# A hybrid Mamba/Conformer layer on eight cores: Z strips, the Conformer's norm, the FFN's norm by column tiles and an FFN in three parts

**Profile.** The page is one execution under the profiler, slowest core; times in us unless marked ns, Lnnn a source line. Parts: engine busy times, 40 slices in busy tenths (PEclk is TensorE's granted clock), DMA queues, the critical chain, the costliest instruction groups (busy, mean ns, idle before and its releaser), DMA issues.

```text
span 2628.9 us, 41418 instructions; the slowest of 8 cores (2611.0 to 2628.9 us)
## 1 busy us (share of the span) xinstructions
PE 2404.1 (91%) x15844; PEld 1496.8 (57%) x15844; DVE 1254.5 (48%) x1657; ACT 837.6 (32%) x1560; POOL 668.3 (25%) x780
## 2 busy tenths in 40 slices
PE   5899989999999999878699987999999999999992
PEld 3576555556655556544356654666656666665661
DVE  3687445555455555457733336444421144444115
ACT  3665445222222222145510002444410044443110
POOL 0000001654546545365311210111101111110330
PEclk9999999999999999999899998999999999999996
DMA  9553473443343433313244543444434544443446
GB/s 208 127 106 58 60 111 72 90 102 68 88 83 77 101 70 88 68 25 54 43 96 102 111 94 52 72 74 73 74 57 67 83 77 72 73 75 54 72 70 136
DMA packets 111778, 215.85 MB, mean 82 GB/s; under 512 B 26144, under 2 KB 56992, under 8 KB 111520
## 3 DMA queue, kind: packets, MB, share of 16 engines
q0 software_dynamic: 42192, 136.02, 32.1%
q1 hardware_dynamic: 69392, 77.18, 11.3%
HBM read 319.53 MB, written 33.04 MB: 134 GB/s over the span
## 4 chain that ended last, share of the span: by engine, by line
PE 82%; DVE 8%; issue 3%; ACT 2%; DMA 2%; POOL 0%; SPq 0%; DVEq 0%; ACTq 0%; POOLq 0%
PE pb L441 54%; PE pb L661 9%; PE pb L747 6%; PE pb L753 6%; DVE arena L1320 1%; PE pb L601 1%; DMA o_x<-work 1%; DVE arena L1383 1%; DVE arena L1352 1%; PE pb L598 1%; DVE arena L1299 1%; DVE work L1137 1%; PE pb L634 1%; PE pb L638 1%; PE pb L588 1%
## 5 line engine op out<-in xcount | busy, mean ns | idle before, releaser
L441 PE MATMUL pb<-arena,wsl 128*128 128x363 bf16 (+5 forms) x10080 | 1622.1, 323 | 98.3 <-ACT work L987 36.2
L441 PEld LDWEIGHTS pb<-arena,wsl 128*128 128x128 bf16 x10080 | 991.7, 99 | 705.3 <-issue 145.4
L1137 DVE SCALAR_TENSOR_TENSOR work<-work,prm_s 128x1120 f32<-128x1120 bf16 (+2 forms) x304 | 416.2, 1370 | 475.6 <-ACT work L1046 337.0
L661 PE MATMUL pb<-arena,work 128*128 128x342 bf16 (+1 forms) x1984 | 249.3, 284 | 5.5 <-DVE work L1249 5.5
L661 PEld LDWEIGHTS pb<-arena,work 128*128 128x128 bf16 x1984 | 163.1, 98 | 85.8 <-issue 11.9
L1035 ACT CAST work<-pb 128x364 bf16<-128x364 f32 (+1 forms) x172 | 79.7, 465 | 351.0 <-PE pb L441 311.9
L753 PE MATMUL pb<-arena,wsl 128*128 128x363 bf16 (+1 forms) x1008 | 174.2, 322 | 10.4 <-DVE arena L1368 10.4
L1401 POOL DMA_DIRECT2D wsl<-w_up x86 | 45.5, 529 | 533.6 <-PE pb L441 515.0
L747 PE MATMUL pb<-arena,wsl 128*128 128x363 bf16 (+1 forms) x1056 | 180.5, 320 | 0.4 <-DMA wsl<-w_down 0.3
L1375 DVE TENSOR_TENSOR arena<-arena,pb 128x363 f32<-128x363 f32 (+1 forms) x96 | 51.2, 533 | 271.5 <-PE pb L753 271.5
L747 PEld LDWEIGHTS pb<-arena,wsl 128*128 128x128 bf16 x1056 | 103.8, 99 | 62.4 <-issue 3.4
(11 more groups left out here) (204 smaller groups left out, 2257.3 us busy)
## 6 DMA issues: line engine op xcount, KB each, us to landing
wsl<-w_in POOLq DMA_DIRECT2D x92, 512.0 KB, 7.4
wsl<-w_up POOLq DMA_DIRECT2D x86, 512.0 KB, 5.6
wsl<-w_down POOLq DMA_DIRECT2D x48, 352.0 KB, 4.4
work<-st_ssm SPq DMA_DIRECT2D x64, 256.0 KB, 2.9
o_sssm<-work SPq DMA_DIRECT2D x64, 256.0 KB, 2.4
wsl<-w_out POOLq DMA_DIRECT2D x32, 512.0 KB, 7.4
arena<-xT SPq DMA_DIRECT2D x20, 448.0 KB, 6.4
arena<-xT SPq DMA_DIRECT2D x16, 545.0 KB, 4.7
```

The costliest lines, as they stand in the source:

```text
L441: x = pe.matmul(pb[bank][:, 0:n], lhsT=w[:, k, :], rhs=rhs(k), start=(first and k == 0), stop=(last and k == nk - 1))
L661: x = pe.matmul(out, lhsT=diag[:, i, :], rhs=rhs, start=(i == 0), stop=(i == 30))
L1137: x = dve.scalar_tensor_tensor(out=dst[:, 0:n], in0=src[:, i:i + n], scalar=w[:, i:i + 1], in1=dst[:, 0:n], op0=ALU.mult, op1=ALU.add)
```

**Old kernel.**

- median of 3 runs: 2632.2 us (2625.62 to 2672.32)
- profiled execution, time: 2629.96 us
- profiled execution, span of the slowest core: 2628.9 us
- spans of the 8 cores: 2611.0 to 2628.9 us
- PE busy: 2404.1 us (91%)
- DVE, ACT, POOL busy: 1254.5 (48%), 837.6 (32%), 668.3 us (25%)
- chain that ended last: PE 82%, DVE 8%, issue 3%, ACT 2%, DMA 2%
- mean granted TensorE clock, 8 cores: 0.961 to 0.966

**Task.**

```python
def mixer(h, ...):
    proj = h @ w_in
    z, xbc, dt, cf_a, cf_g = jnp.split(proj, [s1, s2, s3, s4], axis=-1)
    ...
    y = rmsnorm(y.reshape(b, l, SSD_WIDTH) * jax.nn.silu(z), ssd_norm_w)
    u = cf_a * jax.nn.sigmoid(cf_g)
    u, cf_buf = causal_dwconv(u, cf_buf0, cf_conv_w, cf_conv_b)
    u = jax.nn.silu(layernorm(u, cf_ln_w, cf_ln_b))
    out = jnp.concatenate([y.astype(h.dtype), u], axis=-1) @ w_out
    return out, ssm, ssd_buf, cf_buf

def conv_ffn(h, buf0, w_up, conv_w, conv_b, w_down):
    u = h @ w_up
    u, buf = causal_dwconv(u, buf0, conv_w, conv_b)
    g, v = jnp.split(u, [FFN_DIM], axis=-1)
    return (jax.nn.silu(g) * v) @ w_down, buf
...
x = x + mixer(rmsnorm(x, norm_mix_w), ...)
x = x + conv_ffn(rmsnorm(x, norm_ffn_w), ...)
y = rmsnorm(x, norm_final_w)
```

**Modification.**

- Z stage: Silu of z goes to two buffers in turn; the square, the scaled copy and the norm's work of a strip are put between the evictions of the next strip's tiles. The sum of the Conformer's values is taken by 48 bf16 matmuls with ones after strip 1, instead of 16 adds on GpSimd. LayerNorm's squares are spread over strips 0 to 4, its statistics come after strip 5, it is applied in strips 7 to 14. The roots become Ln and Exp(-0.5 ...) on ScalarE, here and in the other norms, and the reciprocals go.
- Output projection: the first strip runs its three Conformer tiles first, then the SSD half.
- FFN norm: by column tile; the first two "up" pairs run tile by tile, so that tile 0 of four strips goes before tile 1 is needed.
- FFN: parts of 22, 14 and 7 strips. In the first two the halves of "down" strips 0 and 1 are ordered so that the last gated strip is needed later. The third keeps all its "down" weights in SBUF (16 loads, issued during its "up" strips) and goes by column tiles of 416, 416 and 256 over all 16 strips; sums, results and output of a tile stand within the next tile's matmuls, and the last tile's squares are summed by 16 bf16 matmuls.
- The pre-convolution buffers of the FFN are four instead of two.

```diff
-FHALF = ((0, KH), (KH, NKF))
+FPARTS = ((0, KH), (KH, 36), (36, NKF))
+GV0 = (0, 0, 14)
+LT = ((0, 416), (416, 416), (832, 256))
+NL = NKF - 36
...
-        UNITS.append(("down", _o, _k0, 11))
-        UNITS.append(("down", _o, _k0 + 11, _k1 - _k0 - 11))
+    if _p < 2:
+        for _o in range(NK):
+            UNITS.append(("down", _o, _k0, (_k1 - _k0) // 2))
...
+    mean = RE.take(NV)
+    rstdc = RE.take(NV)
+    lsq = [RE.take(NV)]
...
+    zs = [RW.take(NW)]
...
+    lnt = [RW.take(NV), RF.take(NV)]
+    lsq.append(RW.take(NV))
+    zs.append(RF.take(NW))
...
+    pre_f = [RW.take(FPRE, BF16) for _ in range(4)]
...
+    sq5 = [sgl, acc_f[1]]
...
+            if i == 1:
+                for t, (c0, n) in enumerate(VT):
+                    take(4 + t, dve_wrote, ("lnm", t))
+                    for k in range(NK):
+                        E.wait_ge(act_wrote, ("cc", k, 3))
+                        x = pe.matmul(pb[4 + t][:, 0:n], lhsT=ones_b[:], rhs=mixcf[:, k, c0:c0 + n], start=(k == 0), stop=(k == NK - 1))
+                    x.then_inc(*mm_done.post(("lns", t)))
+            if i == 5:
...
+                    pe.matmul(pb[4 + t][:, 0:n], lhsT=ones_f[:], rhs=rstdc[:, c0:c0 + n], start=True, stop=True).then_inc(*mm_done.post(("lnq", t)))
...
+            for t in range(3):
+                part("oc", t)
+                part("oy", t)
+                if o == NK - 1 and t > 0:
+                    sums("n2", rstd2, pool_wrote, ("x1sum", NK - 1, t - 1), t - 1, (1, 3, 5)[t - 1], WT, W0)
...
+        for t in range(3):
+            E.wait_ge(dve_wrote, ("h2", t))
+            for st in (0, NKF, 1, NKF + 1):
+                up_tile(st, t)
+            if t == 0:
+                sums("n2", rstd2, pool_wrote, ("x1sum", NK - 1, 2), 2, 5, WT, W0)
...
+        E.wait_ge(wlast_in, 0)
+
+        def down_last(o, t, k0, k1):
+            a, n = LT[t]
+            b = BANK[("dn", 2, o, t)]
+            if k0 == 0:
...
+            n = LT[2][1]
+            if o == 0:
...
+        for t in (1, 2):
             for o in range(NK):
-                ua, ub = ("down", o, k0, 11), ("down", o, k0 + 11, nb)
-                wa, wb = weights(ua), weights(ub)
...
-                    x.then_inc(*mm_done.post(("dna", hf, o, t), *more))
-                    if o == 0 and t == 0:
-                        E.wait_ge(dve_wrote, ("gv", k1 - 1))
...
+                if o == (4 if t == 1 else 9):
+                    sums("n3", rstd2, pool_wrote, ("x2sum", NK - 1, t - 1), t - 1, N3B[t - 1], LT, 0)
+        for o in range(NK):
+            last_square(o)
...
+            if q > 1:
+                E.wait_ge(dve_wrote, ("lnq", q - 2))
+            act.activation(out=lsq[q % 2], in_=mixcf[:, q, :], func=AF.Square).then_inc(*act_wrote.post(("lsq", q)))
...
+        def norm_cf(q):
+            E.wait_ge(dve_wrote, ("lnx", q))
+            act.activation(out=mixcf[:, q, :], in_=lnt[q % 2], func=AF.Silu, scale=pcf[:, q, 32:33], bias=pcf[:, q, 33:34]).then_inc(*act_wrote.post(("lnout", q)))
...
+        for i in range(NK):
+            squares = list(range(LQ[i], LQ[i + 1])) if i < 5 else []
+            applied = [2 * (i - 7), 2 * (i - 7) + 1] if 6 < i < 15 else []
+            for t, (c0, n) in enumerate(WT):
+                E.wait_ge(mm_done, ("z", i, t))
+                if i > 1:
+                    E.wait_ge(dve_wrote, ("yg", i - 2))
+                act.activation(out=zs[i % 2][:, c0 - W0:c0 - W0 + n], in_=pb[BANK[("z", i, t)]][:, 0:n], func=AF.Silu).then_inc(*act_wrote.post(("z", i, t)))
+                for q in squares[t * len(squares) // 3:(t + 1) * len(squares) // 3]:
+                    square_cf(q)
+                if t < 2:
+                    for q in applied[t::2]:
+                        norm_cf(q)
+            if i > 0:
+                gated(i - 1)
+            if i == 5:
...
+                    act.activation(out=rstdc[:, c0:c0 + n], in_=rstdc[:, c0:c0 + n], func=AF.Ln, bias=epsb[:, 0:1], scale=1.0).then_inc(*act_wrote.post(("lnsd", t)))
...
+                    act.activation(out=rstdc[:, c0:c0 + n], in_=rstdc[:, c0:c0 + n], func=AF.Exp, scale=-0.5).then_inc(*act_wrote.post(("lnr", t)))
+        gated(NK - 1)
...
+
...
+                if t > 0 and o == (6 if t == 1 else 11):
+                    root3(t - 1)
+        root3(2)
 
...
 
         for i in range(NK):
+            if i < 5:
+                for q in range(LQ[i], LQ[i + 1]):
+                    E.wait_ge(act_wrote, ("lsq", q))
+                    if q == 0:
+                        dve.tensor_copy(out=rstdc, in_=lsq[0]).then_inc(*dve_wrote.post(("lnq", q)))
+                    else:
+                        E.wait_ge(dve_wrote, ("lnq", q - 1))
+                        dve.tensor_tensor(out=rstdc, in0=rstdc, in1=lsq[q % 2], op=ALU.add).then_inc(*dve_wrote.post(("lnq", q)))
+            if 6 < i < 15:
+                for q in (2 * (i - 7), 2 * (i - 7) + 1):
+                    if q > 1:
...
+            dve.tensor_tensor(out=yg[i % 2], in0=zs[i % 2], in1=xcx[:, i, :], op=ALU.mult).then_inc(*dve_wrote.post(("yg", i)))
+            if i == 2:
+                for t, (c0, n) in enumerate(VT):
...
+                    dve.tensor_scalar(out=mean[:, c0:c0 + n], in0=pb[4 + t][:, 0:n], scalar1=1.0 / D, scalar2=None, op0=ALU.mult).then_inc(*dve_wrote.post(("lnm", t)))
...
-        E.wait_ge(dve_wrote, ("ry", 2))
+        def norm_ffn(t):
+            c0, n = WT[t]
+            a = c0 - W0
...
+                x = dve.scalar_tensor_tensor(out=h2T[:, k, a:a + n], in0=x1[:, k, a:a + n], scalar=pn[:, k, 1:2], in1=r, op0=ALU.mult, op1=ALU.mult)
+            x.then_inc(*dve_wrote.post(("h2", t)))
+
         for o in range(NK):
             E.wait_ge(xr_in[o % 2], o)
             for t, (c0, n) in enumerate(WT):
                 a = c0 - W0
                 tm = tmp4[t][:, 0:n]
+                if o == NK - 1 and t == 2:
+                    norm_ffn(0)
+                if o == 0:
...
                 dve.tensor_tensor(out=x1[:, o, a:a + n], in0=xr[o % 2][:, a:a + n], in1=tm, op=ALU.add).then_inc(*dve_wrote.post(("x1", o, t)))
-        for t, (c0, n) in enumerate(WT):
...
+                down_add(2, o, t)
+                if o >= late:
+                    result(o - late, t - 1)
+            for o in range(NK - late, NK):
+                result(o, t - 1)
+        for o in range(NK):
+            result(o, 2)
...
-            if i < 6:
-                for s in range(3 * i, min(3 * i + 3, NK)):
-                    if s == 0:
-                        pool.tensor_copy(out=lacc_s, in_=mixcf[:, 0, :]).then_inc(*pool_wrote.post(("lns", 0)))
-                    else:
-                        E.wait_ge(pool_wrote, ("lns", s - 1))
-                        pool.tensor_tensor(out=lacc_s, in0=lacc_s, in1=mixcf[:, s, :], op=ALU.add).then_inc(*pool_wrote.post(("lns", s)))
...
+                    if n_ >= 4:
+                        E.wait_ge(dve_wrote, ("cvf", n_ - 4))
...
+                    if hf == 2 and w_ == 1 and s < k0 + 4:
+                        E.wait_ge(mm_done, ("dn", 1, NK - 1, 2))
+                        for o in range(4 * (s - k0), 4 * (s - k0) + 4):
+                            pool.dma_start(out=w_last[:, o, :, :].rearrange("p k c -> p (k c)"), in_=w_down[o, :, 36 * 128:NKF * 128]).then_inc(*wlast_in.post(0))
...
+        for t, (c0, n) in enumerate(LT[0:2]):
+            acc_ = rstd2[:, c0:c0 + n]
+            for o in range(NK):
+                E.wait_ge(act_wrote, ("sq5", o, t))
+                sq = sq5[(t * NK + o) % 2][:, 0:n]
```

More of the change, by code:

```diff
@@ L108 @@
 ORDER_P = ORDER[:4] + ORDER[8:]
+NV = NW
+VT = [(NV * i // 3, NV * (i + 1) // 3 - NV * i // 3) for i in range(3)]
+LQ = (0, 3, 6, 9, 12, 16)
 UNITS = [("pre", 16 + _s, 0, 16) for _s in ORDER_P]
@@ L119 @@
     UNITS.append(("out", _o, 0, 16))
-for _k0, _k1 in FHALF:
+for _p, (_k0, _k1) in enumerate(FPARTS):
     for _s in range(_k0, _k1):
@@ L123 @@
         UNITS.append(("up", NKF + _s, 0, 16))
-    for _o in range(NK):
-        UNITS.append(("down", _o, _k0, 11))
-        UNITS.append(("down", _o, _k0 + 11, _k1 - _k0 - 11))
+    if _p < 2:
+        for _o in range(NK):
+            UNITS.append(("down", _o, _k0, (_k1 - _k0) // 2))
+            UNITS.append(("down", _o, _k0 + (_k1 - _k0) // 2, (_k1 - _k0) // 2))
 UNIT = {u: i for i, u in enumerate(UNITS)}
@@ L333, in build_program @@
     stf = [RW.take(34) for _ in range(2)]
-    sq5 = acc_f[0]
+    sq5 = [sgl, acc_f[1]]
+    RW.restart()
+    RW.take(1152)
+    RW.take(NW)
+    sq6 = RW.take(NK * LT[2][1], BF16).rearrange("p (o t) -> p o t", o=NK)
     BANK = {}
@@ L709, in pe_program, with part @@
             w1, w2 = weights(("out", o, 16, 16)), weights(("out", o, 0, 16))
-            for t, (c0, n) in enumerate(WT):
+            def part(name, t):
+                c0, n = WT[t]
                 a = c0 - W0
-                take(BANK[("oc", o, t)], dve_wrote, ("x1", o, t))
-                if o == 0 and t == 0:
-                    E.wait_ge(act_wrote, ("lnout", NK - 1))
```

(115 more changed lines are left out.)

337 lines of the change are left out of this document (146 added, 191 removed).

**Predicted.** TensorE was taken to bound the kernel, busy 957 of 968 us from 1605 to 2573 us. Gains of 42 (Z stage), 21 (FFN norm), 8 ("down" starts) and 27 us (end) took 98 us off 2630: 2532 us, range 2510 to 2562.

**Effect.** Run time went down by 3.5%.

The changed kernel takes 2537.59 us (median of 4 runs, the lowest 2533.53) against 2630.52 us; the ratio is 0.9648, with a 95% interval from 0.9621 to 0.9674. The prediction was 2532 us. A ratio is taken against executions of the kernel before that were measured beside it, whose median lay between 2624 and 2632 us from run to run, so that two times of different runs can differ by some us for that reason alone; 0.001 of the ratio is 2.6 us. The changed kernel's own interval is 14 us wide.

A forecast was written before the change was run, and what follows sets the result against it.

The forecast's parts named there:

- Z stage: Silu evictions and the last LayerNorm output cost TensorE 52 us of waits; new order and two buffers gain net 42 us.
- the mean's 48 matmuls: In the Z stage, the added matmuls for the mean cost 8 us, at 0.156 us each.
- The residue in the Z stage: 8 us of TensorE's waits left in the Z stage, as VectorE stays nearly as full against some 130 us of matmuls.
- FFN norm: 23.2 us of waits and about 8 us for sums become one wait of about 8 us; net gain 21 us.
- "Down" starts: 10.4 us of waits at the starts of the FFN's "down" matmuls go to nearly 0; net gain 8 us.
- 42 us of matmuls: Work the third FFN part was said to have ready ahead of its last gated strip.
- late weights: The third FFN part's 7 MB of "down" weights share the queue with "up" loads; 2 us left for them.
- End: After the last "down" matmul, 56 us become some 29 us as tile 0's output leaves under matmuls; net gain 27 us.

**Why the prediction was right, and where a step of it was wrong.**

The time fell from 2630.5 to 2537.6 us, 93 us, because TensorE's idle stretches went, as was forecast: it was busy 2404 us before and 2392 us after. The forecast of 98 us was near in its sum, but its terms erred both ways, and the reason of the largest was wrong. That the sum came out near is in part luck: the Z stage and the end brought 18 us less than forecast, the FFN norm and the "down" starts 11 us more, and 4 us were not in the forecast at all.

- **Z stage: forecast 42 us, from the new order of ScalarE's work and two buffers; measured 33 us, most of it from another part of the change.** This is the step that failed. With order and buffers put back, the kernel took 2540.1 us, 2.5 us more. With only the mean's sum put back on GpSimd it took 2559.6 us, 22 us more. The main cause is that 16 adds of 128x1090 left GpSimd. The first seven strips with LayerNorm's statistics took 86.0 us before and 61.4 after; with the mean put back on GpSimd they took 86.8, with either order. Before, GpSimd had 13 us of work for each of the first strips, against 7.7 us of TensorE's matmuls, and beside it VectorE's adds took 2.2 us on average where they take 1.29 us alone. Which of the two weighed more, GpSimd's own time or VectorE's delay, no run separates. The forecast saw that ScalarE released TensorE last and took ScalarE's order for the cause; GpSimd's and VectorE's adds stood behind it. It counted the mean's 48 matmuls as a cost only. The rest of the stage gained 8 us, of which order and buffers gave 1 to 3; the remainder no run put back.
- **The residue in the Z stage: forecast 8 us, measured 27 us.** In strips 8 to 14 the strip still takes 10.66 us, and behind the stage TensorE waits 10.2 us for weights. GpSimd's remaining add holds VectorE's subtraction (3.6 us for 1.29); without those adds the stage took 152.0 us instead of 174.0. The weights' wait was still 8.1 us then: GpSimd issues those loads in turn with its sums, and each sum waits for ScalarE's square.
- **FFN norm: forecast 21 us, measured 24.7.** The forecast's own terms, 23.2 and 8 us that become 8, give 23. The mechanism was right: with the first "up" strips again strip by strip and the third tile's sum ahead of them, the kernel took 2550.7 us, 13 us more, and 15.4 us by the profiles. The rest, earlier sums and no reciprocals, was not tried by itself.
- **"Down" starts: forecast 8 us, measured about 15.** The wait was sized by its length of 5.2 us. Behind it TensorE runs at a granted clock of 0.50, the 1.2 GHz level, for some us: on one core of the kernel before, the 22 and 21 matmuls behind the two waits took 2.7 and 2.2 us more than at full clock. The Trainium skill's page TensorE: Matmul & The Clock Gate, section What's actually happening, names the same two levels and puts the fall down to idleness; the traces agree, with 0.50 behind a wait of 5.2 us. With plain order at all three starts the kernel took 2554.7 us, 17 us more. The forecast gave the third part "42 us of matmuls" ahead of its last gated strip; they are 42 matmuls (seven strips of six), some 7 us at the 0.177 us each of its first 147, and they sufficed. Its late weights are 16 loads of 224 KB, 3.7 MB and not 7, and the 2 us left for them were not needed: TensorE never waited for them.
- **End: forecast 27 us, measured about 18.** On one core, 53 us followed the last "down" matmul before; after, the third part and the end hold 35 us that are not "down" matmuls (87 us less 336 matmuls of 0.1545 us). Two sizes were wrong, in opposite ways. The output was priced at 223 GB/s; it moved at 338, and 19 us followed the last "down" matmul where 29 were forecast. But GpSimd's sums of squares, 15 adds in 18 us for tile 0, and the roots and adds behind them cost TensorE 10.4 us of waits within the third part, which had no term. With all products put behind the adds the kernel took 2544.1 us, 4 to 6.5 us more, and its transfer still kept up: the overlap of the output is worth a few us only.

The five stretches leave some 4 us of the FFN's gain without a cause; the granted clock there was 1.00 against 0.99, which was only read, not tried.

**What to carry to other kernels.**

When TensorE waits for an eviction, look at what the evicting engine waited for, and then at that engine's neighbour: here the name in the wait was ScalarE's, and the cost was GpSimd's. Sum the work of each engine by strip: one with 13 us in a loop of 7.7 us falls behind, and the two orders tried here only moved the wait that came of it, from ScalarE's evictions to one wait of 22 us for the sum. 7.4 us of extra matmuls were a cheap price for taking 16 adds away from it. Price a wait on TensorE with the slow matmuls behind it.

**What the runs showed of the hardware that was not expected.**

- The output moved at 338 GB/s with column tiles of 416, 416 and 256, and at 219 GB/s in the stretch of the second tile when the widths were 414, 414 and 260; in the kernel before, with 362, 363 and 363, 8.91 MB took some 40 us. Two columns in the cut of a tile were worth 7 us by the profiles; which start of a row is a good one stays open.
- An add or subtraction of 128x1090 with two SBUF inputs takes 1.29 us on VectorE alone and 3.6 us where it starts 0.1 us behind GpSimd's add; GpSimd's add takes 2.5 us in the changed kernel and 3.5 us where VectorE was busy beside it with the mean's work back on GpSimd.
- After a wait of 5.2 us TensorE's granted clock was 0.50 in the 3.5 us that followed and 0.94 on average in the 5 us behind them.
